# Samples in a hybrid decoder layer: scores with raw keys, cross-attention scores in four column groups, retrieval on 64 partitions

### Which function is being tuned?

```python
def compress(k, w):                      # blocks of 32 rows, stride 16
    ch = k.reshape(bsz, lp // CMP_STRIDE, CMP_STRIDE, N_KV, HEAD_DIM)
    blocks = jnp.concatenate([ch[:, :-1], ch[:, 1:]], axis=2)
    return jnp.einsum('bnjhd,hj->bnhd', blocks, w)
...
s_c = jnp.einsum('bthgd,bnhd->bhgtn', qg, ck) * scale - slope * dist_c     # 15 blocks a sample
...
def cross_attn(hn, mk, mv, lp):          # 4 heads of 512, 256 memory rows a sample
    s = jnp.einsum('bthd,bmhd->bhtm', q, mk) * (X_HEAD_DIM ** -0.5)
    p = jax.nn.softmax(s, axis=-1)
    o = jnp.einsum('bhtm,bmhd->bthd', p, mv)
...
def one(xb):                             # PEER: 8 heads, 2 x 128 keys, top 16 of each, top 16 of 256 sums
    s1 = jnp.einsum('thd,kd->thk', q[:, :, 0], k1); s2 = jnp.einsum('thd,kd->thk', q[:, :, 1], k2)
    t1, i1 = lax.top_k(s1, 16); t2, i2 = lax.top_k(s2, 16)
    top, pos = lax.top_k(t1[..., :, None] + t2[..., None, :], 16)
    eidx = i1, i2 at pos; g = softmax(top)
    a = gelu(einsum('thkd,td->thk', u_tab[eidx], xb))
    return einsum('thk,thkd->td', g * a, v_tab[eidx])
```

### What does the change do?

The compressed keys of the samples are no longer formed: the scores of the 256 raw keys are taken, multiplied by the 32 weights of the row's key-value head and summed. The cross-attention scores are all taken by TensorE, each quarter of the feature rows in its own group of 32 output partitions, two key tiles a unit, and a product with `sum4` adds the four groups. The samples' retrieval has one row for each pair of head and sample (64 partitions) and one head's worth of groups. `sel8` and `selT8` are the matching layouts of the samples.

```diff
-        def dve_compress(do, src, dst):
+        def dve_compress(do, src, dst, first=0):
+            n = 4 - first
...
-        COMPRESSED = 10
+        COMPRESSED, COMPRESSED_V = 10, 6
+        def pe_row_weights(pe):
+            pe.wait_ge(S("ld_w"), 32)
+            for hh in range(2):
+                mm = pe.matmul(bank[7][:, 256 + 64 * hh:320 + 64 * hh], lhsT=ident[:, 64 * hh:64 * hh + 1].to_broadcast([P, P]),
+                               rhs=wcmp[:, 0:64], start=True, stop=True)
+            mm.then_inc(S("wr_pe"), 1)
+        def dve_row_weights(dve):
...
+            do(dve.tensor_tensor(WROW, WRAW[:, 0, 0], WRAW[:, 0, 1], ALU.add))
...
-            dve_compress(do, lambda kv, hp: ring[:, s * D + 1024 + 512 * kv:s * D + 1536 + 512 * kv].rearrange(
-                "p (g h c j) -> p g h c j", g=2, h=2, j=STRIDE)[:, :, hp], CKS[:, :, b, :])
+            dve_compress(do, lambda kv, hp: ring[:, s * D + 1536:s * D + 2048].rearrange(
+                "p (g h c j) -> p g h c j", g=2, h=2, j=STRIDE)[:, :, hp], CKS[:, :, b, :], 2)
...
-                pe.matmul(bank[7][rows, 0:NC], lhsT=qs(hp, b), rhs=CKS[:, hp, b, :], start=first, stop=last, **at_)
+                pe.matmul(bank[7][rows, 0:PAST], lhsT=qs(hp, b), rhs=raw[:, :, hp, :], start=first, stop=last, **at_)
...
-            do(dve.tensor_tensor(SS[:, 2 * NK:2 * NK + NC], bank[7][:, 0:NC], cc("dcs"), ALU.add))
+            for half in range(2):
+                do(dve.tensor_tensor(RAWW[:, half * 256:half * 256 + 256].rearrange("p (c j) -> p c j", j=STRIDE),
+                                     bank[7][:, 0:PAST].rearrange("p (c j) -> p c j", j=STRIDE),
+                                     WROW[:, half * STRIDE:(half + 1) * STRIDE].unsqueeze(1).to_broadcast([P, 16, STRIDE]),
+                                     ALU.mult))
+            do.wait()
+            do(dve.tensor_reduce(RAWH, RAWW.rearrange("p (n j) -> p n j", j=STRIDE), AXX, ALU.add))
+            do.wait()
+            do(dve.tensor_tensor(SS[:, 2 * NK:2 * NK + NC], RAWH[:, 0:NC], RAWH[:, 17:17 + NC], ALU.add))
+            do.wait()
+            do(dve.tensor_tensor(SS[:, 2 * NK:2 * NK + NC], SS[:, 2 * NK:2 * NK + NC], cc("dcs"), ALU.add))
...
-                for t in range(4):
-                    pe.matmul(bank[3][0:32, 0:MEM], lhsT=QX[half][:, t, 32 * b:32 * b + 32],
-                              rhs=ring[:, s * D + t * 256:s * D + (t + 1) * 256], start=(j == 0 and t == 0), stop=False)
-                if j:
-                    sample_sums(j - 1)
+                for hh in range(2):
+                    for d in range(4):
+                        t = 4 * hh + d
+                        mm = pe.matmul(bank[3][32 * d:32 * d + 32, 0:MEM], lhsT=QX[half][:, t, 32 * b:32 * b + 32],
+                                       rhs=ring[:, s * D + t * 256:s * D + (t + 1) * 256],
+                                       start=(j == 0 and hh == 0), stop=(j == 15 and hh == 1), tile_position=(0, 32 * d))
+                mm.then_inc(S("mk_used"), 1)
...
-                sample_keys(u)
+                sample_keys(2 * u)
+                sample_keys(2 * u + 1)
...
-            for j in range(8, 16):
-                sample_keys(j)
-                if j == 8:
-                    values(3)
-            sample_sums(15)
+            pe.wait_ge(S("xs_k"), 1)
+            pe.wait_ge(S("x_e"), 8)
+            pe.matmul(bank[0][0:32, 0:MEM], lhsT=cc("sum4"), rhs=XK, start=True, stop=True).then_inc(S("xs_sum"), 1)
+            values(3)
...
-        def dve_sample_dots(dve, j):
...
-                dve_sample_dots(dve, u)
             outputs(2)
-            dve_sample_dots(dve, 8)
-            outputs(3)
-            for j in range(9, 16):
-                dve_sample_dots(dve, j)
             do = Counted(dve, S("xs_dve"))
-            dve.wait_ge(S("mk_used"), 16)
-            do(dve.tensor_reduce(small[0:32, 0:1], bank[3][0:32, 0:MEM], AXX, ALU.max))
+            dve.wait_ge(S("xs_sum"), 1)
+            do(dve.tensor_reduce(small[0:32, 0:1], bank[0][0:32, 0:MEM], AXX, ALU.max))
...
+            outputs(3)
...
+            act.wait_ge(S("mk_used"), 16)
+            act.activation(XK, bank[3][:, 0:MEM], ACT.Copy).then_inc(S("xs_k"), 1)
             keep(7)
...
+        ROWS = (P, P, PH * TS)
...
-        RETRIEVAL.append((2, 0, PH, LAST * marks(2)[2], x_t[:, D:2 * D], x_t[:, 0:D]))
+        RETRIEVAL.append((2, 0, 1, LAST * marks(2)[2], x_t[:, D:D + 256], x_t[:, 0:256]))
...
+            act.activation(QS.rearrange("p (c h t) -> p c h t", c=2, h=PH),
+                           XQ[:, :, TP:NT].rearrange("p (h c) t -> p c h t", c=2), ACT.Copy).then_inc(S("qs"), 1)
...
+        def pe_samples_keys(pe):
+            pe.wait_ge(S("sco_act"), PARTS + 4)
+            pe.wait_ge(S("qs"), 1)
+            for c in range(2):
+                mm = pe.matmul(bank[0][0:PH * TS, c * PK:(c + 1) * PK], lhsT=QS[:, c * PH * TS:(c + 1) * PH * TS],
+                               rhs=KEYS[:, c, :], start=True, stop=True)
+            mm.then_inc(S("sco_pe"), 1)
...
+        def act_samples_keys(act):
+            act.wait_ge(S("sco_pe"), 9)
+            act.activation(x_t[0:PH * TS, D:D + 256], bank[0][0:PH * TS, 0:256], ACT.Copy).then_inc(S("sco_act"), 1)
...
-            pe.matmul(bank[4][:, 0:P], lhsT=cc("sel", rows=TS), rhs=IA[0:TS, :], start=True, stop=True)
-            pe.matmul(bank[5][:, 0:P], lhsT=cc("sel", rows=TS), rhs=WGT[2][0:TS, :], start=True, stop=True)\
-                .then_inc(S("ex_pe"), 1)
+            for n, src in enumerate((IA, WGT[2])):
+                for half in range(2):
+                    r = slice(64 * half, 64 * half + 64)
+                    mm = pe.matmul(bank[4 + n][r, 0:PH], lhsT=ident[0:64, 0:64], rhs=src[0:64, PH * half:PH * half + PH],
+                                   start=True, stop=True, tile_position=(0, 64 * half))
+            mm.then_inc(S("ex_pe"), 1)
```

More of the change, by code:

```diff
@@ L51 @@
 for _name, _n in (("ident", P), ("ones", P), ("d0", P), ("d1", TP), ("cb", QB * TP), ("mc", QB * 16), ("ds", PAST + 1),
-                  ("dcs", NC), ("t", TP), ("sel", P), ("selT", TS), ("kmask", 16), ("selk", P), ("kvm", KV), ("iota", 16), ("column", 63), ("pidx", 1),
-                  ("half_pi", 1), ("eps", 1)):
+                  ("dcs", NC), ("t", TP), ("sel", P), ("selT", TS), ("kmask", 16), ("selk", P), ("kvm", KV), ("iota", 16), ("pidx", 1),
+                  ("half_pi", 1), ("eps", 1), ("sum4", 32), ("sel8", P), ("selT8", TS)):
     C[_name] = (sum(n for _, n in C.values()), _n)
@@ L86, in constants @@
     put("selT", (p[:, None] // 16 == np.arange(TS)[None]))
+    put("sel8", (p[None] % TS == np.arange(TS)[:, None]))
+    put("selT8", (p[:, None] % TS == np.arange(TS)[None]))
+    put("sum4", (p[:, None] % 32 == np.arange(32)[None]))
     put("kmask", (p[:, None] % 16 == np.arange(16)[None]))
@@ L90, in constants @@
     put("iota", np.tile(np.arange(16), (P, 1)))
-    put("column", np.tile(np.arange(63) == 31, (P, 1)))
     put("pidx", p[:, None])
@@ L801, in build @@
         WC = wcmp[:, :].rearrange("p (a b j) -> p a b j", a=2, b=2)
-        def dve_compress(do, src, dst):
-            prod = b_st[:, :].rearrange("p (t g c j) -> p t g c j", t=8, g=2, j=STRIDE)
-            for t in range(4):
+        def dve_compress(do, src, dst, first=0):
+            n = 4 - first
+            prod = b_st[:, 0:n * 512].rearrange("p (t g c j) -> p t g c j", t=2 * n, g=2, j=STRIDE)
+            for t in range(first, 4):
                 for half in range(2):
                     w = WC[:, t // 2, t % 2, half * STRIDE:(half + 1) * STRIDE]
-                    do(do.eng.tensor_tensor(prod[:, 2 * t + half], src(t // 2, t % 2),
+                    do(do.eng.tensor_tensor(prod[:, 2 * (t - first) + half], src(t // 2, t % 2),
@@ L810, in dve_compress @@
                                             w.unsqueeze(1).unsqueeze(1).to_broadcast([P, 2, 8, STRIDE]), ALU.mult))
             do.wait()
-            do(do.eng.tensor_reduce(HALVES, b_st[:, :].rearrange("p (n j) -> p n j", j=STRIDE), AXX, ALU.add))
+            do(do.eng.tensor_reduce(HALVES[:, 0:32 * n], b_st[:, 0:n * 512].rearrange("p (n j) -> p n j", j=STRIDE), AXX, ALU.add))
             do.wait()
-            hv = HALVES.rearrange("p (t h c) -> p t h c", t=4, h=2)
+            hv = HALVES[:, 0:32 * n].rearrange("p (t h c) -> p t h c", t=n, h=2)
@@ L815, in dve_compress @@
             return do(do.eng.tensor_tensor(dst, hv[:, :, 0, 0:NC], hv[:, :, 1, 1:NC + 1], ALU.add))
-        COMPRESSED = 10
+        COMPRESSED, COMPRESSED_V = 10, 6
+        WRAW = c_st[:, 1600:1728].rearrange("p (e h j) -> p e h j", e=2, h=2)
+        WROW = c_st[:, 1728:1760]
+        def pe_row_weights(pe):
[4 more added lines that the diff above has]
+            mm.then_inc(S("wr_pe"), 1)
@@ new lines, in dve_row_weights @@
+        def dve_row_weights(dve):
+            do = Counted(dve, S("wr"))
+            dve.wait_ge(S("wr_pe"), 1)
+            for hh in range(2):
```

(94 more changed lines are left out.)

20 lines of the change are left out of this document (9 added, 11 removed).

### What did one profiled run look like?

How to read it: one execution, slowest core, us unless ns; L and a number is a source line. 1 busy time by engine, 2 the same in 40 slices (tenths; PEclk the granted TensorE clock), 3 DMA queues, 4 the chain that set the end, 5 groups by cost and what they waited for, 6 DMA issues and landing times.

```text
span 2714.4 us, 23155 instructions
## 1 busy us (share of the span) xinstructions
PE 2041.5 (75%) x7513; PEld 1284.2 (47%) x7513; DVE 1407.4 (52%) x2520; ACT 291.1 (11%) x736; POOL 1033.9 (38%) x1039
## 2 busy tenths in 40 slices
PE   8999999767889999799950000777777667778776
PEld 6887777545658786288840000222223222233222
DVE  4104656557431104113599999566657674455444
ACT  1001111123310001002010000000000000011000
POOL 2004665453110000000148887554553464445442
PEclk9999999767989999899985555999999989999999
DMA  8433333142234444943669999999999889999997
GB/s 339 142 136 148 109 109 120 40 141 61 80 122 143 153 141 169 374 151 125 273 268 410 428 427 415 427 427 427 427 427 387 371 345 428 427 427 427 427 427 338
DMA packets 107290, 757.94 MB, mean 279 GB/s; under 512 B 12952, under 2 KB 12984, under 8 KB 17800
## 3 DMA queue, kind: packets, MB, share of 16 engines
q0 software_dynamic: 82720, 582.35, 51.8%
q1 hardware_dynamic: 24496, 174.66, 17.4%
HBM read 748.67 MB, written 12.48 MB: 280 GB/s over the span
## 4 chain that ended last, share of the span: by engine, by line
PE 46%; DMA 30%; DVE 13%; issue 7%; POOL 2%; ACT 1%; DVEq 0%; POOLq 0%; SPq 0%; ACTq 0%
PE bank L335 15%; DMA sb_mk_t<-in_peer_v,sb_z_t 13%; DMA sb_m_t<-in_peer_v,sb_z_t 10%; PE bank L2011 6%; PE bank L324 6%; PE bank L670 4%; PE bank L663 4%; DMA sb_mk_t<-in_peer_u,sb_z_t 3%; DVE sb_ring L1970 2%; DMA sb_ring<-in_peer_u,sb_z_t 2%; PE bank L1660 1%; DMA sb_ring<-in_mem_v 1%; PE bank L546 1%; PE bank L611 1%; PE bank L1174 1%
## 5 line engine op out<-in xcount | busy, mean ns | idle before, releaser
L2011 PE MATMUL bank<-sb_ring,sb_con 128*128 128x512 f32 x800 | 382.1, 623 | 429.3 <-DMA sb_ring<-in_peer_v,sb_z_t 424.1
L2011 PEld LDWEIGHTS bank<-sb_ring,sb_con 128*128 128x128 f32 x800 | 149.4, 196 | 660.8 <-issue 491.3
L1878 POOL DMA_INDIRECT sb_ring<-in_peer_u,sb_z_t x124 | 209.5, 1690 | 132.3 <-DVE sb_ring L1979 44.8
L2011 PE MATMUL bank<-sb_m_t,sb_con 128*128 128x512 f32 x400 | 186.3, 609 | 58.3 <-DMA sb_m_t<-in_peer_v,sb_z_t 58.3
L335 PE MATMUL bank<-sb_x_t,sb_ring 128*128 128x264 f32 x1024 | 228.2, 386 | 0.0
L2011 PE MATMUL bank<-sb_mk_t,sb_con 128*128 128x512 f32 x400 | 184.7, 604 | 56.9 <-DMA sb_mk_t<-in_peer_v,sb_z_t 56.9
L1878 POOL DMA_INDIRECT sb_ring<-in_peer_v,sb_z_t x132 | 148.0, 1121 | 176.0 <-PE bank L2011 144.1
L335 PEld LDWEIGHTS bank<-sb_x_t,sb_ring 128*128 128x128 f32 x1024 | 194.6, 190 | 33.3
L1979 DVE SCALAR_TENSOR_TENSOR sb_ring<-sb_ring,sb_y_t 128x2048 f32<-128x2048 f32 x64 | 146.1, 2291 | 107.2 <-DMA sb_ring<-in_peer_u,sb_z_t 106.3
L335 PE MATMUL bank<-sb_y_t,sb_ring 128*128 128x264 f32 x768 | 171.2, 386 | 0.0
L1997 ACT ACTIVATE sb_con<-sb_con,sb_h_t 128x128 f32<-128x128 f32 x196 | 77.8, 401 | 858.2 <-PE bank L2011 857.6
(11 more groups left out here) (431 smaller groups left out, 3191.4 us busy)
## 6 DMA issues: line engine op xcount, KB each, us to landing
sb_ring<-in_w_z SPq DMA_DIRECT2D x28, 1024.0 KB, 4.8
sb_ring<-in_w_xk SPq DMA_DIRECT2D x16, 1024.0 KB, 4.9
sb_ring<-in_w_xv SPq DMA_DIRECT2D x16, 1024.0 KB, 5.1
sb_ring<-in_w_out SPq DMA_DIRECT2D x16, 1024.0 KB, 4.8
sb_ring<-in_w_xq SPq DMA_DIRECT2D x16, 1024.0 KB, 4.7
sb_ring<-in_mem_k SPq DMA_DIRECT2D x16, 1024.0 KB, 4.8
sb_ring<-in_mem_v SPq DMA_DIRECT2D x16, 1024.0 KB, 7.9
sb_ring<-in_w_xo SPq DMA_DIRECT2D x16, 1024.0 KB, 4.8
```

What stands on the lines that cost most here:

```text
L1878: pool.indirect_dma_start(SLOT[slot], None, A[table], bass.IndirectOffsetOnAxis(IXS[half][:, k:k + 1], 0))\
L2011: mm = pe.matmul(bank[b0 + q][:, :], lhsT=DIAG[j], rhs=SLOT[k][:, q * 512:(q + 1) * 512], start=start, stop=stop)
```

### What were the times without the change?

| what | value |
| --- | --- |
| median of three runs | 2719.11 us |
| the profiled execution: its time, its span | 2716.22 us, 2714.4 us |
| TensorE busy | 2041.5 us (75%) |
| VectorE busy | 1407.4 us (52%) |
| DMA over the span | 757.94 MB, mean 279 GB/s |
| DMA from 1700 to 1900 us, and from 2300 to 2500 us | 427 GB/s |
| chain that ended last | PE 46%, DMA 30%, DVE 13%, issue 7% |

### Faster or slower?

The kernel now needs 2.5% less time.

The changed kernel takes 2652.73 us, the median of four runs (2646.5 to 2656.2 us), against 2719.56 us before: a ratio of 0.9752, 95% interval 0.9731 to 0.9774. That is 66.8 us less. The forecast was 44 us less, and its range ended at 2655 us, 2 us above the median. The profiled execution took 2651.85 us, its span is 2649.8 us.

A forecast was written before the change was run, and what follows sets the result against it. The prediction took the attention loop, the samples' cross-attention and the final expert gathers to lie on the path that sets the end. Gains of 10 + 9 + 25 = 44 us gave 2675 us, range 2655 to 2694.

The forecast's parts named there:

- three stretches: Attention loop, cross-attention of the samples and expert gathers at the end, each claimed to lie on the path setting the end.
- 10 in the attention loop: Attention loop: 10 us gained, from halved VectorE compression less longer TensorE products and small VectorE operations.
- 9 in the cross-attention: Cross-attention: 9 us gained, as the memory values' wait starts sooner but twelve of sixteen loads still follow.
- 25 in the gathers: Expert gathers: 25 us gained, almost all of the 25.5 us lost while the samples' retrieval blocks VectorE.
- priced a key tile at 2 us: Cross-attention: eight products in four rotating column groups keep a tile near 2 us, with two tiles taken per unit.
- VectorE's halved compression: Attention loop: half of 2.69 us products and 2.30 us sum goes, about 2.5 us by eight rounds, 20 us.
- the longer score products: Attention loop: 256-column products replace 15-column ones, about 0.4 us more by sixteen, 6 us, or 12 us at half clock.
- some small operations: Attention loop: row weights and four more VectorE operations add about 2 us, some of it behind the GLU product.
- the prediction said 10: Cross-attention: the keys are done about 10 us sooner.
- The strongest way to slower: No group overlap (20 us in all), longer score products cancelling the compression, rate staying low: about 2739 us; slower given 0.03.
- A third condition: Expert gathers, within the slower case: the transfer rate stays low for another reason; no separate size given.

### Why the prediction had the direction right and the size wrong

The prediction named the three stretches that the change shortens, and all three did shorten; it gave 44 us (10 in the attention loop, 9 in the cross-attention, 25 in the gathers) where 66.8 us were measured. Two steps of that sum failed. In the attention loop it left out that a shorter wait raises TensorE's clock, which makes the products behind the wait cheaper (15.9 us in the stretch). In the cross-attention it priced a key tile at 2 us, where 0.95 us were measured. A loss of 6 to 10 us was missing from the sum as well, so by luck the number came out nearer to the measured one than its terms were. The measured sum is: attention 26.7 us (29.0 us shorter, begun 2.3 us later) and cross-attention 23.7 us, both from the traces; retrieval 25.2 us, less 9.7 us for shifted tiles, both from runs with that part alone undone. That makes 65.9 us.

**The attention loop: 10 us forecast, 26.7 us measured.** The prediction took VectorE's halved compression (20 us), and set against it the longer score products of TensorE at either clock and some small operations. It let the products that the change does not touch cost what they had cost. In the kernel before, TensorE waits for VectorE in each of the eight rounds, and each time it is at the lower of its two levels (1.2 instead of 2.4 GHz) by 2 us after the wait at the latest. TensorE's instructions of one round before the change, in order of time (start us, us, engine, line; in brackets the idle time before), show it:

```profile
647.68 0.59 PE L969 MATMUL bank<-sb_z_t 64*128 64x256 f32 x2
...
653.20 1.12 PE L1024 MATMUL bank<-sb_con,sb_m_t 128*128 128x128 f32 x4 [3.69 <-DVE sb_m_t L1006]
654.24 1.22 PE L968 MATMUL bank<-sb_z_t 64*128 64x256 f32 x2
655.26 1.06 PE L969 MATMUL bank<-sb_z_t 64*128 64x256 f32 x2
```

The same product (L969) takes 0.59 us ahead of the wait of 3.69 us and 1.06 us behind it. After the change the wait in the corresponding round is 0.33 us and the products (L997 and L998 are the old L968 and L969) stay short:

```profile
654.67 0.66 PE L1053 MATMUL bank<-sb_con,sb_m_t 128*128 128x128 f32 x4 [0.33 <-DVE sb_m_t L1035]
655.26 0.70 PE L997 MATMUL bank<-sb_z_t 64*128 64x256 f32 x2
655.80 0.59 PE L998 MATMUL bank<-sb_z_t 64*128 64x256 f32 x2
```

Not every round became as good: the clock still falls after four of the eight waits, and stays at 1.00 after the other four. The granted clock of the stretch rose from 0.79 to 0.91. The scores of the samples, the only products of the stretch that grew, first before and then after (busy us, mean ns):

```profile
L1150 PE MATMUL bank<-sb_x_t 128*32 128x15 f32 x32 | 3.9, 198 | 0.0
```

```profile
L1181 PE MATMUL bank<-sb_ring,sb_x_t 128*32 128x256 f32 x32 | 10.3, 406 | 0.0
```

Three terms make up the change: TensorE's waits for VectorE fell from 33.5 to 15.7 us, 17.8 us less (the prediction said 20); the longer scores cost 6.4 us more (it said 6 to 12); and all other products, the same in number, took 15.9 us less, since TensorE's whole busy time fell from 111.30 to 101.79 us in spite of the scores. The prediction had no term for the last. Together that is 27.3 of the 29.0 us.

That the clock is a cause and not a companion was shown by adding work. With four products whose results nobody reads put into TensorE's wait in each round, the kernel before, with VectorE's work unchanged, became 18.7 us faster (ratio 0.9936, interval 0.9914 to 0.9958), its stretch falling from 145.5 to 130.9 us at a clock of 0.92. That VectorE's load is what makes the wait was shown from the other side. With the old load put back into the changed kernel, the stretch went from 116.5 to 150.4 us and its clock to 0.81, although the load itself is only 19 us. The Trainium skill says in "TensorE: Matmul & The Clock Gate", under "What's actually happening", that "the default state is throttled, and activity releases the throttle"; the trace agrees, with 0.79 without the added products and 0.92 with them.

**The cross-attention: 9 us forecast, 23.7 us measured.** The prediction saw that products in rotating groups of output partitions overlap, but said that a key tile "stays near 2 us", from the total time of the value products (25.2 us for 64, 0.39 us each). That price was wrong twice. Those products have 512 columns and the key products 256, which by half the price gives 8 * 0.39/2 = 1.6 us a tile. And the total mixes both levels of the clock: in the kernel before, four value products take 1.94 us at a granted clock of 0.50 and 1.06 us at 1.00, and eight in a row at the full clock 1.92 us, 0.24 us each. Half of that by eight is 0.96 us. Measured are 0.95 us. The key tile of before, with its four products (L1318) and the product that adds VectorE's half (L1326), takes 2.28 us, from 1038.55 to 1040.83 us (start us, us, engine, line):

```profile
1038.55 1.91 PE L1318 MATMUL bank<-sb_ring,sb_c_st 128*32 128x256 f32 x8
1040.31 0.59 PE L1326 MATMUL bank<-sb_x_t,sb_con 128*32 128x256 f32 x2
1040.83 0.44 PE L1340 MATMUL bank<-sb_con,sb_m_t 128*128 128x128 f32 x2
```

The chain of waits shows when the last key tile begins, first before and then after; in the row of 1.91 us after the change two tiles go through, 32 records:

```profile
1099.13 1.91 PE bank L1318 x8
```

```profile
1009.22 1.91 PE bank L1361 x32
...
1032.30 9.18 DMA sb_ring<-in_mem_k
...
1041.52 1.07 PE bank L1361 x16
```

The last key tile begins 1041.5 - 1001.5 = 40 us after the first score instead of 1099.1 - 1031.0 = 68 us, 28 us sooner where the prediction said 10. TensorE's busy time in the stage fell from 93.85 to 71.21 us, about what the stage gained. The pace of the keys is now set by their transfers: the chain passes through two of them, 8.27 and 9.18 us long (4.77 and 7.09 us before). Summed in one group instead, with all else as changed, a tile costs 3.5 us, the cross-attention 127.1 instead of 89.3 us, and the kernel 2687.01 us. So the gain needs the overlap: without it the cross-attention would be longer than the 113.0 us of before. The Trainium skill, "TensorEngine Tiling (Array Packing)", under "Theoretical Speedup", gives up to 4x where a dimension is at most 32; here 3.5/0.95 is 3.7.

**The gathers: 25 us forecast, 25.2 us for the retrieval alone.** This term was right, in size and in mechanism. In the kernel before, the transfer rate fell to between 333 and 395 GB/s for 200 us because VectorE was busy with 16 groups on 8 partitions and its slots were not freed: GpSimd, which issues the gathers, waited for VectorE's dot products three times, 44.8 us in all. In the changed kernel no such wait is left in that part. With the old retrieval put back into it, the three waits returned with 44.7 us, the rate fell again, and the kernel took 2677.93 instead of 2652.73 us.

**The term that the sum did not have: 6 to 10 us lost.** The constants grew by 105 columns, which moves every tile behind them by 420 bytes in each partition. The steady rate of the gathers fell from 427 to 424 GB/s, for some 1,200 us of saturated transfers; 3/427 of that is about 8 us. With 23 unused columns added, so that the tiles start where they did modulo 512 bytes, the changed kernel took 2643.02 us at 427 GB/s; the kernel before, shifted by 105 unused columns, took 2725.56 us instead of 2719.45 us at 424 GB/s. The prediction gave the wider constants no price.

**The strongest way to slower** supposed that the groups do not overlap and that the longer score products cancel the compression. The first was made so in a run, by summing in one group, and cost 34.3 us; in the changed kernel the groups do overlap. The second did not occur: the longer products cost 6.4 us against 17.8 us less waiting. A third condition, a rate that stays low for another reason, came true in small, with 424 instead of 427 GB/s.

The main cause of the measured outcome, outright: two waits and one piece of TensorE's work were shortened, each worth 24 to 27 us. In the attention loop TensorE waits 17.8 us less for VectorE, and about half of the gain is its clock, which falls after four waits instead of eight (15.9 us less for the same products; 14.6 us gained in the kernel before by added products alone). In the cross-attention it is the overlap of four groups of output partitions (0.95 us a tile instead of 3.5 us). In the gathers it is VectorE freeing slots in time (25.2 us).

### What carries over to other kernels?

Where TensorE waits some microseconds in each round of a loop, price the wait twice: for itself, and for the products behind it, whose time at either level can be read beside the wait. Take the price of a product from single rows of its own number of columns, at a known clock, not from the total of a group that ran at both levels. When a change resizes a tile at the front of the layout, everything behind it moves: compare the steady transfer rate before and after, and pad the tile if it fell.

### What was not expected of the hardware?

Added work made a kernel faster: 32 products that nobody reads took 18.7 us off (2702.04 against 2720.71 us). And the rate of saturated gathers of 8 KB rows depends on where the tiles, the slots among them, start in a partition: 427 against 424 GB/s for a shift of 420 bytes, in both kernels.
